# A decoder layer on eight cores: the order of ScalarE and VectorE at two seams, and an eighth PSUM bank in the ring

**Profiler page.** How to read it: one execution, slowest core, us unless ns; L and a number is a source line. 1 busy time by engine, 2 the same in 40 slices (tenths; PEclk the granted TensorE clock), 3 DMA queues, 4 the chain that set the end, 5 groups by cost and what they waited for, 6 DMA issues and landing times.

```text
span 766.8 us, 15960 instructions; the slowest of 8 cores (761.7 to 766.8 us)
## 1 busy us (share of the span) xinstructions
PE 722.4 (94%) x5775; PEld 497.7 (65%) x5775; DVE 369.9 (48%) x799; ACT 271.7 (35%) x573; POOL 151.6 (20%) x161
## 2 busy tenths in 40 slices
PE   2788879999999998999999999999999999999996
PEld 1655567757576775854884774874864865855854
DVE  0322767776757656541644434533543533534523
ACT  3535525333334332531450450440540531521511
POOL 4222711645363352210020000000000000000000
PEclk9898789999999999999999999999999999999999
DMA  9999997967989739960301201201201211201001
GB/s 154 209 184 156 229 172 98 176 141 181 158 171 149 156 57 159 180 105 0 110 4 55 86 3 55 84 1 56 83 1 56 83 9 48 83 16 41 29 1 56
DMA packets 55010, 72.76 MB, mean 95 GB/s; under 512 B 14468, under 2 KB 42886, under 8 KB 54934
## 3 DMA queue, kind: packets, MB, share of 16 engines
q0 software_dynamic: 32320, 36.70, 34.0%
q1 hardware_dynamic: 22614, 35.04, 14.5%
HBM read 90.46 MB, written 14.86 MB: 137 GB/s over the span
## 4 chain that ended last, share of the span: by engine, by line
PE 90%; DMA 3%; DVE 2%; issue 2%; ACT 2%; POOL 1%; DVEq 0%; POOLq 0%; ACTq 0%
PE ps L726 29%; PE ps L734 25%; PE ps L444 13%; PE ps L571 7%; PE ps L758 4%; DMA ada<-w_ada 3%; PE ps L495 2%; PE ps L463 1%; PE ps L382 1%; PE ps L475 1%; PE ps L671 1%; PE ps L415 1%; PE ps L404 1%; PE ps L556 1%; DVE acc L1170 1%
## 5 line engine op out<-in xcount | busy, mean ns | idle before, releaser
L726 PE MATMUL ps<-hT,wff 128*128 128x256 bf16 (+1 forms) x2048 | 230.2, 275 | 3.0 <-DVE tmpy L1167 1.7
L726 PEld LDWEIGHTS ps<-hT,wff 128*128 128x128 bf16 x2048 | 200.5, 98 | 31.7 <-issue 3.8
L734 PE MATMUL ps<-wff,f1T 128*128 128x512 bf16 (+1 forms) x928 | 194.6, 372 | 0.0
L1797 POOL TENSOR_TENSOR stat<-stat,mhalf 128x1 f32<-128x1 f32 (+1 forms) x64 | 57.2, 896 | 538.9 <-DVE stat L1173 538.7
L1031 ACT ACTIVATE rr<-ps,bF 128x256 f32<-128x256 f32 x256 | 117.4, 472 | 111.6 <-PE ps L726 65.6
L734 PEld LDWEIGHTS ps<-wff,f1T 128*128 128x128 bf16 x928 | 90.8, 98 | 101.4
L1167 DVE TENSOR_TENSOR f1T<-rr 128x256 bf16<-128x256 f32 x256 | 106.6, 425 | 77.9 <-ACT rr L1031 77.2
L1167 DVE TENSOR_TENSOR tmpy<-ps,gt1B 128x512 f32<-128x512 f32 (+1 forms) x33 | 22.3, 675 | 129.2 <-PE ps L734 109.4
L1042 ACT ACTIVATE tmpA<-X 128x1024 f32<-128x1024 f32 x14 | 14.8, 1057 | 153.8 <-DVE X L1167 153.8
L1826 POOL TENSOR_TENSOR X<-tmpx,X 128x512 f32<-128x512 f32 x32 | 41.9, 1320 | 23.7 <-DVE tmpx L1167 23.7
L1170 DVE SCALAR_TENSOR_TENSOR hb<-X,stat,g1B 128x1024 bf16<-128x1024 f32 x28 | 37.4, 1352 | 1.6 <-POOL stat L1797 1.6
(11 more groups left out here) (205 smaller groups left out, 668.7 us busy)
## 6 DMA issues: line engine op xcount, KB each, us to landing
wff<-w_ff POOLq DMA_DIRECT2D x16, 1024.0 KB, 19.7
ada<-w_ada POOLq DMA_DIRECT2D x12, 1024.0 KB, 19.4
X<-x_p SPq DMA_DIRECT2D x16, 512.0 KB, 9.7
y_p<-X SPq DMA_DIRECT2D x14, 512.0 KB, 2.9
x_scr<-X SPq DMA_DIRECT2D x12, 512.0 KB, 5.8
X<-x_scr SPq DMA_DIRECT2D x12, 512.0 KB, 3.9
wout<-w_out POOLq DMA_DIRECT2D x2, 1024.0 KB, 15.3
win_u<-w_in POOLq DMA_DIRECT2D x2, 512.0 KB, 21.6
```

The source lines that it names most:

```text
L726: ins = eng.matmul(ps[:, 0:w], lhsT=wff1[p][:, k, o:o + 128], rhs=h[:, k, 0:w], start=(k == 0), stop=(k == 7))
L734: ins = eng.matmul(ps[:, 0:w], lhsT=f1T[:, k, rows(j)], rhs=wff2[:, k, lo:lo + w], start=(k == 0), stop=(k == 31))
L1797: return eng.tensor_tensor(out=out, in0=in_, in1=mhalf[:, 0:n], op=ALU.pow)
```

**Starting point.**

| what | value |
|---|---|
| three runs | lowest 767.81 us, median 883.3 us, highest 893.87 us |
| the profiled execution, its own time | 768.81 us |
| its span on the slowest core (core 4), which the rows show | 766.8 us |
| spans of the 8 cores | 761.7 to 766.8 us |
| mean granted TensorE clock of the cores | 0.979 to 0.988 of full speed |
| TensorE (PE) busy | 722.4 us, 94% |
| VectorE (DVE) / ScalarE (ACT) / GpSimd (POOL) busy | 48% / 35% / 20% |
| chain that ended last | PE 90%, DMA 3%, DVE 2%, issue 2%, ACT 2% |

**Computes.**

```python
h = rmsnorm(x, g_mix) * (1.0 + sc1) + sh1
u, v, bg, cg, hin = split(h @ w_in)            # five groups of 512 columns
u = gelu(u); v = rmsnorm(gelu(v), g_v)         # v normed per head
a_out = u * chunk_spatial_mix(v, w_s, b_s)     # 128-row chunks, 8 heads
b_out = bg * short_conv(cg * hin)              # width 3, causal
x = x + gt1 * (concat([a_out, b_out]) @ w_out)
h2 = rmsnorm(x, g_ffn) * (1.0 + sc2) + sh2
x = x + gt2 * (square(relu(h2 @ w_ff1)) @ w_ff2)
y = rmsnorm(x, g_final)
```

**Patch.** Stage A uses bank 7 in the ring from its tile 5 on, up to the end of B's first tile, when the bank leaves the ring again. ScalarE copies the turned rows of B's first tile ahead of the last tap of stage A, and takes the C copy of the last column group ahead of the tap before. VectorE does three of the four y products and sums of B's first tile ahead of the first square of the second tile, and the fourth ahead of the second square.

```diff
+    def turn_to(self, first, without=None):
+        n = self.i % len(self.ring)
+        self.ring, self.i = first + [b for b in self.ring[n:] + self.ring[:n] if b != without], 0
...
         for i in range(3, NT):
+            if i == 5:
+                banks.turn_to([7])
             v(i, 0)
...
         for i in range(NT):
+            if i == 1:
+                banks.turn_to([], 7)
             for f in range(32):
                 ff1(i, f)
...
             if i + 1 < NT:
                 a_h(i + 1, 1)
-            ch(i, 2)
-            if i + 2 < NT:
-                a_squares(i + 2, 0)
-            ch(i, 3)
-            if i + 2 < NT:
-                a_squares(i + 2, 1)
-            elif i + 1 == NT:
+                ch(i, 2)
+                if i + 2 < NT:
+                    a_squares(i + 2, 0)
+                ch(i, 3)
+                if i + 2 < NT:
+                    a_squares(i + 2, 1)
+            else:
+                c_of(7, 2)
+                c_of(7, 3)
+                tap0(7, 2)
                 b_h_out(0, 0)
                 b_h_out(0, 1)
+                tap0(7, 3)
...
-                if i == 1 and f < 4:
-                    y_out_of(0, f // 2, f % 2)
+                if (i, f) == (1, 0):
+                    y_out_of(0, 0, 0)
+                    y_out_of(0, 0, 1)
+                    y_out_of(0, 1, 0)
+                if (i, f) == (1, 1):
+                    y_out_of(0, 1, 1)
```

**Effect.** Run time went down by 0.55%.

The changed kernel takes 765.2 us (median of 7 runs), the kernel before 769.37 us (median of its 7 runs). Three of those seven, the 883.3 and 893.87 us of the first table and one of 810.25, were slow runs, which the ratio leaves out. The ratio is 0.9945, 95% interval 0.9935 to 0.9955: 4.2 us less, between 3.5 and 5.0.

What follows compares the result with a forecast made beforehand. The prediction took TensorE, busy 94%, to bound the kernel where the change acts. Gains of 1.9 us (stage seam) and 1.7 us (B's second tile) sum to 3.6; 768.3 less 3.6 gives about 764.7 us, range 761 to 769.

Steps and rivals of the forecast that it cites:

- the level: Whole kernel: starting time of 768.3 us, from the profiled execution (768.81) and the lowest run (767.81).
- The seam: Between stages A and B: copies ahead of the tap and no bank wait start the first ff1 product 1.9 us sooner.
- Nothing is handed on: End of stage A: the late tap ends near 292.8, VectorE needs it only from 294.45, so no delay follows.
- The second tile: B's second tile: three y pairs in a row free banks some 3 us sooner; TensorE's waits of 1.03 and 0.70 us go.
- The rival: Whole kernel: denser TensorE granted as much less clock again takes about 770 us; slower by over 2% had chance 0.04.

**Why the prediction was right, and where its reasons were not.**

**The main cause.** The kernel became 4.2 us faster (3.5 to 5.0) because three waits of TensorE, 3.70 us in all, are gone: 1.28 us for ScalarE's copies of B's first turned rows and 0.69 us for a bank at the seam of the stages, and 1.73 us for banks held by VectorE's y products in B's second tile. The intervals around them became 2.02 and 2.05 us shorter on the traces, 0.12 us came back behind the first, and 2.02 + 2.05 - 0.12 = 3.95 us lies inside what was measured. The time from the turning of B's first rows to the end of the program fell by the same 3.95 us on the slowest core after (476.43 us before, 472.48 after on that core). That such a wait is time one for one was also seen the other way: with the copies made twice ff1 began 2.22 us later and the kernel took 3.7 us more (2.4 to 5.0), the rest of it a lower clock. The forecast was 3.6 us less from a level of 768.3, so 764.7 us; measured were 4.2 less from 769.4, so 765.2. That the times lie 0.5 apart is in part luck: the level was set 1.1 us too low and the gain 0.6 too small.

**The seam: right, 1.9 forecast, 2.02 measured.** The forecast let the copies start when the tap before is done (a tap is ScalarE's part of the short convolution for one column group), and let the bank's wait fall too. Both are needed: with ScalarE's order alone the interval from the turning to ff1 was 3.94 us, with both 3.37, before 5.39. The eighth bank alone left it at 5.39: the wait only moved from the bank to the copies (1.94 in place of 0.69 and 1.28).

**"Nothing is handed on": nearly.** The forecast said that the last tap, put behind the copies, delays nothing. The late tap was no hindrance, but the last B product on VectorE (done at 297.57 + 0.48 = 298.05) now ends just before the out projection that reads it (298.20). TensorE got there 2.02 us sooner, VectorE's chain did not: 6.64 us from the turning to that product's start before, 6.65 after. So the first four ff1 products and the wait behind them take 3.91 us and not 3.79; with ScalarE's order alone, where TensorE comes 0.57 us later, they take 3.79. If TensorE got there sooner still, by these rows it would only wait longer for VectorE; no run tries it.

**The second tile: right in sum, wrong in what earns it.** The forecast gave the 1.73 us of the two waits to the y order and said that the eighth bank gives nothing beyond the seam. With the y order alone the interval was 5.11 us against 7.16; but with the eighth bank alone it was 5.43. Each of the two removes nearly all of the wait, so the second to come adds little: with the y order put back in the changed kernel it was 5.43 us, 0.32 more than with the whole change. The step that failed was to look for the bank's worth in places where a wait for a bank was listed apart from those already booked to the y order. The two waits for y's products were waits for banks. Bank 7 is out of the ring again when this tile starts, but while it was in, it took one of the places in the line, so each of the tile's first four ff1 products gets a bank one place earlier: the third gets that of the first y product, done long before, and only the fourth waits, 0.15 us, for the second.

**Its size: 2.05 and not 1.73.** Here each restart after a wait cost more than the wait that is listed. The third and fourth ff1 product took 1.03 us each when they stood alone and the first two together 1.91 us, while four in a row take 3.66 us: 1.91 + 1.03 + 1.03 - 3.66 = 0.31 us that the pieces cost beside the 1.73 us between them. The idle time that the profile lists ahead of an instruction leaves that out. (The ends of matmul rows are modelled; the 2.05 us are read from starts alone.)

**The rival did not come, but the clock did have a part.** The forecast feared a lower granted clock from a denser TensorE. The cores show 0.979 to 0.986 after and 0.979 to 0.988 before, and the spread between the cores of one run (757.7 to 763.4 us) comes from ahead of the seam: the cores reach it between 285.3 and 290.9 us, and from there to the end all eight take 472.4 to 472.5 us. What the traces show is the opposite: at the seam the clock fell to 0.50 (1.2 GHz) on cores where TensorE had stood. The number of such cores, out of 8, went with the wait ahead of ff1: none without one (the change, ScalarE's order alone, the y order put back), one at 1.28 us (the kernel before; the y order alone), three at 1.94 (the eighth bank alone), all 8 at 3.5 (the copies made twice). That is one profile of each kernel; why one core falls and its neighbour with the same wait does not stays open. It costs 1.4 to 1.6 us on the core that has it. The page "TensorE: Matmul & The Clock Gate" of the Trainium skill, section "Part 1: The HAM clock gate", says that the array has two rates, 1.2 and 2.4 GHz, set by how busy it has been; the traces agree with 0.50 and 1.00. In the profiled execution of the kernel before it was worth little: the one core with the lower clock took 477.8 us from the turning of B's first rows to the end and the others 476.3 to 476.5, which made it the slowest, at 766.8 us, but a core without it had 766.6. What it was worth in the other runs stays open.

**What to carry to other kernels.**

Where an engine waits for a buffer, ask first which two things could free it, an earlier reader or a longer ring; they remove the same wait, so their gains must not be added, and one of them is to be measured alone. A wait removed on a busy engine shows its worth in the interval between two fixed pieces of work on that engine, read on every core: here that was good to 0.05 us, while the time of the kernel had an interval of over 1 us. The Trainium skill, page "PSUM — Partial Sum Buffer", section "Summary: rules for kernel authors", says that a matmul should go to another bank than the one being read. The ring does that, and the wait of 1.03 us arose where the next bank in turn was still being read by VectorE; no run here writes a bank that is being read.

**What was not expected of the hardware.**

A stand of TensorE of only 1.28 us, shortly behind one of 0.69, was followed on one core of 8 by some 3 us at half the clock, and one of 3.5 us on all 8. On that one core the second cost is as large as the first: 1.4 us for a wait of 1.28.
